# Starting the side queue's first loads one modulation slice later

### What is the reference?

```python
silu_c = jax.nn.silu(c)                                # c: (1, 1024)
for layer in range(2):
    mod = silu_c @ w_ada[layer] + b_ada[layer]         # w_ada: (1024, 9216)
    sh1, sc1, g1, sh2, sc2, g2, sh3, sc3, g3 = split(mod, 9)
    h = rmsnorm(x, norm_g[layer, 0]) * (1 + sc1) + sh1  # x: (256, 1024)
    x = x + 0.5 * g1 * ((silu(h @ w1) * (h @ w3)) @ w2)  # w1, w3: (1024, 2816)
    ...                                                # attention, second SwiGLU
...                                                    # four layers of the second block, last norm
```

### Which lines change?

GpSimd's wait ahead of the side loads is on slice 3 instead of slice 2. The loads, their order among themselves and everything else stay.

```diff
@@ start_pool
             last.then_inc(start_pool_done, 1)
-            pool.wait_ge(ada_loaded[2], 16)
+            pool.wait_ge(ada_loaded[3], 16)
             pool.dma_start(row[:, :], row_in.to_broadcast([P, NROW])).then_inc(start_loaded, 16)
             pool.dma_start(rope[:, :, :, :], rope_in).then_inc(start_loaded, 16)
             pool.dma_start(gates, b_gate_in[0:1, :].to_broadcast([P, 3 * D])).then_inc(gates_loaded, 16)
             pool.wait_ge(start_loaded, 32)
```

### What does the profiler show before the change?

How to read it: one execution, slowest core, us unless ns; L and a number is a source line. 1 busy time by engine, 2 the same in 40 slices (tenths; PEclk the granted TensorE clock), 3 DMA queues, 4 the chain that set the end, 5 groups by cost and what they waited for, 6 DMA issues and landing times.

```text
span 3672.5 us, 46373 instructions
## 1 busy us (share of the span) xinstructions
PE 3623.0 (99%) x20180; PEld 2754.1 (75%) x20180; DVE 1836.2 (50%) x3184; ACT 747.8 (20%) x1468; POOL 15.6 (0%) x43
## 2 busy tenths in 40 slices
PE   7999999999999999999999999999999999999999
PEld 6946696894679587588866679677667977757795
DVE  7854387683536445125732227547412663532384
ACT  1004300101520053211121211033311113421110
POOL 1000000000000000000000000000000000000000
PEclk9999999999999999999999999999999999999999
DMA  9663478654234433334442334433233443333342
GB/s 389 252 261 127 155 280 315 256 184 169 107 128 161 183 115 115 138 138 154 168 160 92 142 135 161 171 127 115 93 135 119 161 181 141 115 129 146 136 169 103
DMA packets 42490, 598.99 MB, mean 163 GB/s; under 512 B 4736, under 2 KB 4752, under 8 KB 6192
## 3 DMA queue, kind: packets, MB, share of 16 engines
q1 hardware_dynamic: 41024, 589.94, 43.2%
q0 software_dynamic: 1264, 6.10, 0.4%
HBM read 594.97 MB, written 1.05 MB: 162 GB/s over the span
## 4 chain that ended last, share of the span: by engine, by line
PE 97%; DVE 1%; DMA 1%; ACT 0%; issue 0%; SPq 0%; DVEq 0%
PE ps L1366 12%; PE ps L2795 12%; PE ps L616 11%; PE ps L499 9%; PE ps L392 8%; PE ps L478 5%; PE ps L2253 4%; PE ps L519 3%; PE ps L2286 3%; PE ps L812 3%; PE ps L2695 3%; PE ps L1761 2%; PE ps L1781 2%; PE ps L3022 2%; PE ps L1756 2%; PE ps L829 2%
## 5 line engine op out<-in xcount | busy, mean ns | idle before, releaser
L616 PE MATMUL ps<-hT,ring 128*128 128x128 f32 (+1 forms) x3136 | 407.9, 292 | 0.0
L616 PEld LDWEIGHTS ps<-hT,ring 128*128 128x128 f32 x3136 | 392.7, 192 | 18.3 <-issue 3.8
L499 PE MATMUL ps<-ring,aT 128*128 128x512 f32 x784 | 341.5, 593 | 0.0
L499 PEld LDWEIGHTS ps<-ring,aT 128*128 128x128 f32 x784 | 148.0, 190 | 178.4 <-issue 178.2
L478 PE MATMUL ps<-ring,aT 128*128 128x512 f32 x448 | 197.4, 598 | 0.0
L228 DVE SCALAR_TENSOR_TENSOR memT<-big,silu_c,memT 128x512 f32<-128x512 f32 x238 | 178.8, 751 | 8.0
L541 ACT ACTIVATE big<-x 128x1024 f32<-128x1024 f32 x34 | 35.9, 1057 | 698.6 <-DVE x L593 389.9
L2253 PE MATMUL ps<-hT,ring 128*128 128x256 f32 x768 | 171.6, 380 | 0.0
L2253 PEld LDWEIGHTS ps<-hT,ring 128*128 128x128 f32 x768 | 144.9, 190 | 25.6 <-issue 7.6
L478 PEld LDWEIGHTS ps<-ring,aT 128*128 128x128 f32 x448 | 84.8, 192 | 100.8 <-issue 100.8
L2795 PE MATMUL ps<-big 128*128 128x128 f32 x1152 | 140.4, 275 | 0.0
(11 more groups left out here) (575 smaller groups left out, 5701.0 us busy)
## 6 DMA issues: line engine op xcount, KB each, us to landing
ring<-weights_in SPq DMA_DIRECT2D x244, 2048.0 KB, 7.8
big<-ada_in SPq DMA_DIRECT2D x34, 2048.0 KB, 8.1
ring<-ada_in SPq DMA_DIRECT2D x2, 2048.0 KB, 26.4
big<-b_gate_in POOLq DMA_DIRECT2D x1, 1536.0 KB, 17.5
x<-x_in SPq DMA_DIRECT2D x1, 1024.0 KB, 4.9
big<-b_gate_in POOLq DMA_DIRECT2D x1, 1024.0 KB, 8.7
big<-mem_in POOLq DMA_DIRECT2D x1, 1024.0 KB, 5.3
out<-big SPq DMA_DIRECT2D x2, 512.0 KB, 2.6
```

Source lines behind the costliest of these rows:

```text
L499: last = pe.matmul(ps[:, 2 * t + half, :], aT[:, 4 * c + k, t * P:(t + 1) * P], w[:, k, half * 512:(half + 1) * 512], start=first, stop=(4 ...
L616: last = pe.matmul(ps[:, bank + m // 2, (m % 2) * SEQ + at:(m % 2) * SEQ + at + n], w[:, k, m * P:(m + 1) * P], hT[:, k, at:at + n], start ...
```

### How long did it take before?

| | |
|---|---|
| time, median of 3 runs | 3674.41 us (3674.11 to 3675.62) |
| time of the profiled execution | 3674.21 us, span 3672.5 us |
| TensorE matmul busy | 3623.0 us, 99% |
| VectorE busy | 1836.2 us, 50% |
| mean granted TensorE clock | 0.995 |
| DMA, mean over the span | 163 GB/s |
| DMA, 28 to 38 us and 38 to 44 us | 427 and 434 GB/s |
| side loads: row, rope, gate biases, small weights | 368, 16, 1536 and 288 KB |
| VectorE reads slice 5 / adds the gate biases of slice 4 | at 67.14 us / at 73.65 us |
| VectorE reads chunk 2 | at 61.88 us |

### What happened to the run time?

The edit hardly moved the run time (-0.19%).

The changed kernel takes 3669.55 us (median of 20 runs, 3666.76 to 3671.97); the kernel before, run beside it, 3674.69 us. The ratio is 0.9981, with a 95% interval from 0.9975 to 0.9988: 5.1 us, or 0.14% by the medians. A few executions of some of the kernels here take about 9 us more, and the one of them that was profiled had a long stretch at half clock; the medians stand clear of them.

What follows compares the result with a forecast made beforehand. The prediction held the kernel bound by TensorE almost everywhere, but by arriving data in the first 54 us. Restarting TensorE near 48.8 instead of 53.59 us gains 4.8 us, with nothing given back: 3669.6 us, between 3667.2 and 3672.6.

Steps and rivals of the forecast that it cites:

- The bytes and the landing: First 54 us: without the side queue's 2.2 MB, slice 1 lands some 5 us earlier, near 32.4, and slice 3 near 37.4.
- The start of the second half: TensorE's restart after its first half: near 48.8 us instead of 53.59, a gain of 4.8 us.
- whatever happens: TensorE's first half was taken to end at 44.6 us regardless of when the slices land.
- the prediction's terms for reduce matmuls, modc and hT: Between TensorE's halves: two groups of reduce matmuls at 0.95 us each, then 2.2 us for modc and hT.
- The side loads behind slice 3 give nothing back: Side loads run beside slice 4 and chunk 2; the queue's hole at 60 to 65 us absorbs the backlog, costing nothing.
- The rival of the prediction: Side loads delay slice 4 or chunk 2; VectorE waits the gain plus 1.5 us, 3675.9 us; no separate chance given.
- The clock: Around TensorE's second half: up to 2 us more won at full speed, or up to 1 us lost if it falls.
- the forecast gain of 4.8: At TensorE's restart: 4.8 us won by starting the second half near 48.8 us.

### Why was the prediction right, and where a step of it missed?

**The main cause.** In the kernel before, 2.2 MB of side loads (row, rope, gate biases, small weights) moved beside weight chunks 0 and 1 and modulation slice 1 through DMA engines that were full at about 425 GB/s. Slice 1 was read at 37.55 us after a wait of 9.47 us, and TensorE's second half, which needs its sums, could start only at 53.59. With the side loads behind slice 3, slice 1 is read at 32.05 us and the second half starts at 49.29, 48.34 in a second profile: 4.3 and 5.3 us earlier. The time fell from 3674.69 to 3669.55 us, 5.1 us. That it is the bytes was shown from both sides: with row and rope issued as early as before and only the 1.5 MB of gate biases behind slice 3 the kernel took 3670.19 us, and with the gate biases loaded a second time early it took 3678.27 us, slice 3 arriving too late by 2.45 us and the second half starting at 56.94.

**The bytes and the landing: right.** 2.2 MB at some 420 GB/s were put at 5 us, with slice 1 near 32.4 and slice 3 near 37.4; they were there at 32.05 and before 37.14. The sharing shows in the queues' own rows: in the kernel before, from 27 to 32 us, the side queue had 46.6% of the engines' time and the hardware queue 52.1%; from 17 to 37.5 us the side queue's share makes 5.7 us, and slice 1 came 5.5 us later than without it. The Trainium skill, page "DMA: Bandwidth & Descriptors", section "Queues, rings and completion order", says that each DMA engine goes round between the queues that have work, a packet at a time. By that rule the trace agrees: 82 packets against 84 in those 5 us.

**The start of the second half, "near 48.8": right in size, wrong in its reason.** The prediction took the end of TensorE's first half as fixed at 44.6 us "whatever happens". It isn't: in three profiles with the early slices the half took 16.97, 16.21 and 15.52 us and ended at 45.40, 44.46 and 43.68, because TensorE's clock, at half level when the half began, rose at 34.3, 32.6 and 31.1 us; less half of the time before the rise, each comes to 14.0 us (of the reading of the clock ahead of the rise, see the last section). In all three the second half started 3.9 us after its end, at 49.29, 48.34 and 47.57, where the prediction's terms for reduce matmuls, modc and hT make 4.1. The kernel before hides this: with a first half of 16.97 us in its second profile it still started at 53.57, as slice 1 landed at the same time. The change took the DMA out of that chain and put TensorE's clock into it. So the gain at this point was 4.3, 5.3 and 6.0 us in the three profiles, and that the forecast start of 48.8 lies among them is in part luck. The changed kernel's 20 times lie between 3666.76 and 3671.97. Earlier slices would bring little more: with slice 1 1.5 us later than in the changed kernel the second half still started at 49.19.

**The side loads behind slice 3 give nothing back: right.** They ran between 37 and 60 us, and the hole at 60 to 65 us took up the backlog, 423 GB/s instead of 213: chunk 3, issued 5.5 us earlier, landed when it had before, and slice 6 followed it without a gap. But the slack shrank: slice 6 lands at 68.3 us and is read at 70.39, 2.1 us later, where it was 5.0 before. The loads that go with the weights wait for places in the ring or in `big`, so they moved along with the compute; only the side queue's bytes had to fit in between. The rival of the prediction, a wait for slice 4 or chunk 2 and 3675.9 us, did not come: slice 4 landed at 42.0 us and was read at 51.67.

**The clock: the loss was foreseen, its cause is now shown.** The prediction allowed 2 us more if the clock stayed up behind the pause, or 1 us less if it fell as before and the second half began sooner after the fall. In the first profile the second half took 16.77 us instead of 15.80, 1 us less won; in the second 15.74. The clock fell to 1.2 GHz at 48.0 us, in the pause before the second half, in the first profile, and at 49.7 us, 1.3 us after the half had begun, in the second. It fell in all seven profiles that have the pause. With the pause filled by eight matmuls of zeros, the granted clock stayed at 1.00 over 44 to 54 us and the half took 14.05 us, and the median time was 3667.85 us, 1.7 us less. The Trainium skill, page "TensorE: Matmul & The Clock Gate", section "Part 1: The HAM clock gate", says that the clock is halved when TensorE has been idle, by a monitor that runs freely and is not reset when a kernel starts. By that rule the trace agrees: in the same kernel the clock rose at 34.3 us in one execution and at 32.6 in another, and fell at 48.0 and 49.7.

**Left out of the prediction: the late stretches at half clock.** The two first profiles differ by 5.2 us, and only 3.3 of these are there at 80 us. The other 1.9 come from stretches near 1100, 1305, 2425 and 2660 us. In a second profile of the kernel before these stretches were like the changed kernel's and its span was 3672.5 us all the same, and in a second profile of the changed kernel the late part cost 0.9 us instead of giving 1.9: they are chance. The median gain of 5.1 us fits the lead behind the second half in the three profiles with early slices, which was 3.3, 5.3 and 6.1 us. That the first pair's restart (4.3 us) and spans (5.2) come near each other and near the forecast gain of 4.8 is luck: 4.3 less 1.0 plus 1.9.

### What carries over to other kernels?

While the DMA engines are full, a load of another queue that nobody needs yet delays the one that everybody waits for by its own bytes; add up the bytes of all queues between the last landing and the one that is waited for, and put the idle ones behind it. The gain ends where the next engine's own work ends: look for the wait that comes second. Here it was TensorE's first half: slice 1 could come 1.5 us later without moving the start of the second. When the lead between two profiles changes far from the edit, profile the same kernel twice before explaining it.

### What was not expected of the hardware?

- Filling a pause of 2.2 us with matmuls of zeros kept the clock up and made the following 64 matmul records take 14.05 us, instead of 16.77 and 15.74 in two profiles without them. The median time fell by 1.7 us, as the second of these would have it. One profile shows it.
- The granted clock of a profile can't be trusted at the start of a program. The records of the clock begin with its first change. Where that was the rise near 33 us (four of the profiles, the first of the kernel before among them), everything ahead of it reads 1.00. Those four read 1.00 over 28 to 38 us with 34 or 35 matmul records in 10 us, while the next 6 us at the same reading hold 29 or 30. In the changed kernel's second profile 10 records fill 4.36 us ahead of the rise, and 54 fill 11.30 us behind it, about half the time each. The kernel before:

```profile
28.00:38.00 10.00, 9.74 (x34) 8.20 (x35) 0.53 (x2) 0.20 (x1) 0.26 (x1) 1.00 1.00 427
38.00:44.00 6.00, 6.00 (x30) 5.29 (x29) 5.72 (x10) 0.00 (x0) 0.00 (x0) 1.00 1.03 434
```

- The side queue is slow to take its share: in the changed kernel it moved 0.12 MB in the first 5 us after its issue, 0.42 in the next and 1.04 in the third, row and rope first, the gate biases behind them. With the side loads behind slice 1 it moved 0.21 MB from 32 to 37 us, and slice 3 still landed at 36.7, before VectorE was done with slice 1.
